# The last 27 of 128 first keys' experts computed densely, the other picks gathered with bounds, V products by groups of 32 columns

**Profile.** One profiled execution on the slowest core, in us unless ns is written; L12 is line 12 of the kernel. 1 busy time (PEld: TensorE's weight loads), 2 busy tenths in 40 slices (PEclk: granted clock), 3 DMA queues, 4 the chain that ended last, 5 costly groups with the idle time before them and its releaser, 6 DMA issues. The chain is left out here.

```text
span 3578.6 us, 48388 instructions
## 1 busy us (share of the span) xinstructions
PE 3166.0 (88%) x19430; PEld 2380.5 (67%) x19430; DVE 2148.9 (60%) x3254; ACT 1133.4 (32%) x1839; POOL 731.4 (20%) x623
## 2 busy tenths in 40 slices
PE   8999889998787788888888779999997889998999
PEld 8984489997232244334433226998996789997889
DVE  5599865447556555555555545546886745666554
ACT  4383444342111111121111103333453344353453
POOL 0012100005455544444444451000000000000000
PEclk9999999999999999999999999999997889999999
DMA  6544344367999999999999995665440045644344
GB/s 231 182 154 135 130 130 160 112 241 302 420 420 420 420 419 419 419 420 419 419 420 419 420 420 197 194 199 164 130 142 30 3 130 173 176 137 142 118 130 165
DMA packets 172246, 884.13 MB, mean 247 GB/s; under 512 B 22800, under 2 KB 25360, under 8 KB 104960
## 3 DMA queue, kind: packets, MB, share of 16 engines
q0 software_dynamic: 75888, 546.87, 36.9%
q1 hardware_dynamic: 93456, 330.35, 27.8%
q10 hardware_dynamic: 2688, 3.90, 0.9%
HBM read 873.99 MB, written 7.05 MB: 246 GB/s over the span
## 5 line engine op out<-in xcount | busy, mean ns | idle before, releaser
L394 DVE TENSOR_TENSOR held_trailing<-weight_ring,held_leading 128x1024 fp32r<-128x1024 f32 x440 | 537.0, 1226 | 423.7 <-ACT held_leading L389 420.7
L389 ACT ACTIVATE held_leading<-weight_ring 128x1024 fp32r<-128x1024 f32 x440 | 463.9, 1058 | 714.2 <-PE lin_in_acc L560 204.5
L2447 PE MATMUL gather_banks<-one_store,gather_spread 128*128 128x512 f32 x1120 | 514.6, 604 | 148.4 <-DMA one_store<-in_peer_v,gather_index 148.4
L2602 DVE SCALAR_TENSOR_TENSOR one_store<-one_store,gather_inv_col,gather_hn 128x2048 f32<-128x2048 f32 x140 | 329.2, 2351 | 315.4 <-DMA one_store<-in_peer_u,gather_index 315.4
L2447 PE MATMUL gather_banks<-gather_expert_rows,gather_spread 128*128 128x512 f32 x896 | 412.5, 606 | 107.0 <-DMA gather_expert_rows<-in_peer_v,gather_index 107.0
L2447 PEld LDWEIGHTS gather_banks<-one_store,gather_spread 128*128 128x128 f32 x1120 | 205.0, 191 | 450.1 <-issue 409.2
L2602 DVE SCALAR_TENSOR_TENSOR gather_expert_rows<-gather_expert_rows,gather_inv_col,gather_hn 128x2048 f32<-128x2048 f32 x116 | 272.7, 2351 | 251.1 <-DMA gather_expert_rows<-in_peer_u,gather_index 251.1
L2447 PEld LDWEIGHTS gather_banks<-gather_expert_rows,gather_spread 128*128 128x128 f32 x896 | 164.8, 191 | 345.6 <-issue 315.1
L2378 POOL DMA_INDIRECT one_store<-in_peer_u,gather_index x140 | 223.5, 1597 | 425.2 <-PE gather_banks L2447 302.6
L2522 ACT ACTIVATE gather_spread<-consts,gather_coef 128x128 f32<-128x128 f32 x252 | 83.7, 392 | 658.7 <-DVE gather_coef L2540 466.5
L560 PE MATMUL lin_out_acc<-lin_out_parts,held_leading 128*128 128x256 f32 x1280 | 234.7, 286 | 12.3 <-DVE held_trailing L394 6.5
(11 more groups left out here) (723 smaller groups left out, 6250.4 us busy)
## 6 DMA issues: line engine op xcount, KB each, us to landing
weight_ring<-in_w_in SPq DMA_DIRECT2D x176, 512.0 KB, 3.5
weight_ring<-in_w_out SPq DMA_DIRECT2D x112, 512.0 KB, 3.6
weight_ring<-in_w_att SPq DMA_DIRECT2D x64, 512.0 KB, 4.2
weight_ring<-in_w_gate SPq DMA_DIRECT2D x40, 512.0 KB, 3.5
weight_ring<-in_w_key SPq DMA_DIRECT2D x32, 512.0 KB, 3.5
weight_ring<-in_w_value SPq DMA_DIRECT2D x32, 512.0 KB, 3.4
weight_ring<-in_w_query SPq DMA_DIRECT2D x32, 512.0 KB, 3.5
weight_ring<-in_w_o SPq DMA_DIRECT2D x32, 512.0 KB, 4.4
```

The lines of the kernel that those rows point to most:

```text
L389: self.nc.scalar.activation(leading, x, ACT.Copy).then_inc(self.led, 1)
L394: return self.nc.vector.tensor_tensor(trailing, x, leading.bitcast(F32), ALU.subtract)
L2447: mm = nc.tensor.matmul(total[:, q], spread[:, turn_of[i] % spreads], row_at(n)[:, q * WIDE:(q + 1) * WIDE], start=pick == 0, stop=pick == ...
L2602: v.scalar_tensor_tensor(out=row_at(n), in0=row_at(n), scalar=inv[:, t:t + 1], in1=hn[:, t], op0=ALU.mult, op1=ALU.mult, accum_out=dots[:, ...
```

**Starting point.**

| what | before |
|---|---|
| median of 3 runs | 3581.76 us (3581.04 to 3584.54) |
| profiled execution, span | 3578.6 us |
| expert stage: first gather issued, last V products | 831.3 us, from 2177.4 us |
| PE, DVE, ACT, POOL busy | 3166.0, 2148.9, 1133.4, 731.4 us |
| software DMA queue (the gathers) | 546.87 MB, 36.9% of 16 engines' span |

**Reference program.**

```python
# h: normed tokens (256, 2048); 8 heads, two sets of 128 keys each, 16384 = 128 * 128 experts
# s1, s2 = scores of the two halves of a head's query against its keys
# the 16 best (first, second) pairs of each head by s1 + s2; weight = softmax over the 16
expert = first * 128 + second                      # 8 * 16 = 128 picks a token
dots   = einsum(h, peer_u[expert])                 # one row of 2048 of U for each pick
coef   = gelu_tanh(dots) * weight
x      = x + einsum(coef, peer_v[expert])          # one row of 2048 of V for each pick
```

**Patch.** The experts with a first key of 101 to 127 are not gathered. 27 plain tiles of transposed U and 27 of V (1.05 MB each) are loaded in the same ring of 9 buffers; TensorE multiplies each of them by all 256 tokens. Gates are built from one-hot rows of the second key and weights on the first key by small products. The gathers have a bound, so that rows at or over it are skipped. The V gathers use indices crossed between partitions, so that one tile holds 4 picks of 32 tokens; 4 tiles are multiplied together, each into its own 32 output partitions. V follows U by 20 picks, searches take 6 dots a unit and not 16, and the memory attention's products come after pick 207. Core of the diff (the helpers that cross coefficients and indices, and the moves of buffers, are left out):

```diff
+DENSE = 27
+KEPT = PEER_KEYS - DENSE
+QUARTER = P // 4
...
-    per, lag, slots, spreads = 8, 12, ROW_SLOTS, 8
+    slots, lag = ROW_SLOTS, TOPK + 4
-    order = [x for n in range(total_picks + lag) for x in (("u", n), ("v", n - lag)) if 0 <= x[1] < total_picks]
+    first_at = {4 + 3 * j: j for j in range(DENSE)}
+    second_at = {140 + 66 * j // DENSE: j for j in range(DENSE)}
+    for step in range(steps):
+        order += [("u", step)] if step < total_picks else []
+        order += [("d", first_at[step])] if step in first_at else []
+        order += [("e", second_at[step])] if step in second_at else []
+        order += [("v", step - lag)] if step >= lag else []
...
+        def slot_comes_free(eng, n):
+            kind_before, i_before = order[before_it[n]]
+            if kind_before == "u":
+                eng.wait_ge(dotted, i_before + 1)
+            elif kind_before == "d":
+                eng.wait_ge(dense_made, i_before + 1)
+            elif kind_before == "e":
+                eng.wait_ge(dense_used, i_before + 1)
+            else:
+                eng.wait_ge(added, i_before // 4 + 1)
...
+                        ins = nc.gpsimd.indirect_dma_start(row_at(n), None, table, rows, bounds_check=KEPT * P - 1, oob_is_err=False)
...
+                def multiply_first(j):      # 16 products of 128x256 with mem, the normed tokens
+                    for c in range(DC):
+                        mm = nc.tensor.matmul(dense_sums, row_at(n)[:, c * P:(c + 1) * P], mem[:, c], start=c == 0,
+                                              stop=c == DC - 1, skip_group_check=True)
+                def multiply_second(j):     # 8 products of 128x512
+                    for t in range(TILES):
+                        for q in range(4):
+                            mm = nc.tensor.matmul(banks[:, 4 * t + q], dense[:, j, t * P:(t + 1) * P], row_at(n)[:, q * WIDE:(q + 1) * WIDE],
+                                                  start=t == 1 and j == 0, stop=t == 0 and j == DENSE - 1, skip_group_check=True)
+                def add_rows(g):
+                    for j in range(4):
+                        lands(pe, at["v", 4 * g + j])
+                    for q in range(4):
+                        for j in range(4):
+                            mm = nc.tensor.matmul(banks[QUARTER * j:QUARTER * j + QUARTER, 4 * t + q], spread[:, unit % 2, 4 * j + u],
+                                                  row_at(at["v", 4 * g + j])[:, q * WIDE:(q + 1) * WIDE], start=g == 0,
+                                                  stop=g == groups - 1, skip_group_check=True)
+                    mm.then_inc(added, 1)
+                for step in range(steps):
+                    ahead_of(step)           # searches' scores, crossings, gates, memory attention
+                    if step in first_at:
+                        multiply_first(first_at[step])
+                    if step in second_at:
+                        multiply_second(second_at[step])
+                    if step >= lag and (step - lag) % 4 == 3:
+                        add_rows((step - lag) // 4)
...
-                    v.scalar_tensor_tensor(out=row_at(n), in0=row_at(n), scalar=inv[:, t:t + 1], in1=hn[:, t],
-                                           op0=ALU.mult, op1=ALU.mult, accum_out=dots[:, t, pick:pick + 1]).then_inc(dotted, 1)
+                    v.scalar_tensor_tensor(out=product[:], in0=row_at(n), scalar=inv[:, t:t + 1], in1=hn[:], op0=ALU.mult, op1=ALU.mult,
+                                           accum_out=dots[:, t, pick:pick + 1]).then_inc(dotted, 1)
```

More of the change, by code:

```diff
@@ L2009, in __init__ @@
         self.acc, self.sums, self.upright = banks, banks[:, 0], banks[:, 1]
-        self.inverse_row = InverseRoot(k.nc, s, SEQ, "row", [narrow[:, c] for c in range(4)])
+        self.inverse_row = InverseRoot(k.nc, s, SEQ, "row", narrow[0:4])
         self.squared, self.summed, self.featured, self.row_made, self.turned, self.col_made, self.evicted, self.scaled = (
@@ L2233, in search @@
         chosen, at, raw, wheref, row, col = self.chosen, self.at, self.raw[:, u % 2], self.wheref, self.row, self.col
-        hit_a, hit_b, first, second = self.hit_a, self.hit_b, self.first, self.second
+        hit_a, hit_b, number = self.hit_a, self.hit_b, self.number[:, u % 2]
+        t, mine = self.place(u)
+        first, second = (x[:, t, mine] for x in self.place_of)
         def then(ins):
@@ L2284, in search @@
         dve.wait_ge(step, at_row)
-        counted(v.tensor_reduce(first[:], hit_a, AX.X, ALU.add))
+        counted(v.tensor_reduce(first, hit_a, AX.X, ALU.add))
         dve.wait_ge(step, at_col)
[L2287 to L2290, removed]
+        then(v.tensor_reduce(second, hit_b, AX.X, ALU.add))
+        then(v.scalar_tensor_tensor(out=number, in0=first, scalar=float(PEER_KEYS), in1=second, op0=ALU.mult, op1=ALU.add))
+        v.tensor_copy(self.index[:, t, mine], number).then_inc(self.picked, 1)
+        yield
     def finish(self, dve, u):
@@ L2299, in finish, with searches @@
         dve.wait_ge(self.step, self.counted(v.tensor_scalar(self.weight[:, t, mine], raw, self.inv[:, 0:1], None, ALU.mult)))
+        v.scalar_tensor_tensor(out=self.kept[:, t, mine], in0=self.place_of[0][:, t, mine], scalar=KEPT - 0.5,
+                               in1=self.weight[:, t, mine], op0=ALU.is_lt, op1=ALU.mult).then_inc(self.finished, 1)
+    def searches(self, dve):
+        for u in range(1, self.UNITS):
+            yield from self.search(dve, u)
+        self.finish(dve, self.UNITS - 1)
+        yield
@@ new lines, with __init__, turn, copy @@
+class GatesOfExperts:
+    TOKENS = 8
+    GROUPS = SEQ // TOKENS
+    def __init__(self, k, s, choice, act, banks, hot, weighed, turned, bank):
+        self.k, self.choice, self.act, self.banks, self.bank = k, choice, act, banks, bank
+        self.hot, self.weighed, self.turned = hot, weighed, turned
+        self.gate_turned, self.gate_copied, self.built, self.gated, self.applied, self.gate_step = (
+            s.sem(f"gates_{x}") for x in ("turned", "copied", "built", "gated", "applied", "step"))
+    def turn(self, pe, t):
+        c = self.choice
+        pe.wait_ge(c.finished, PEER_HEADS * (t + 1))
+        for n, x in enumerate((*c.place_of, c.weight)):
+            mm = self.k.nc.tensor.transpose(self.bank[:, n * P:(n + 1) * P], x[:, t], self.k.const("ident"))
+        mm.then_inc(self.gate_turned, 1)
+    def copy(self, act, t):
+        act.wait_ge(self.gate_turned, t + 1)
+        self.k.nc.scalar.activation(self.turned[t], self.bank[:, 0:3 * P], ACT.Copy).then_inc(self.gate_copied, 1)
+    def build(self, dve, g):
+        k, v, n = self.k, self.k.nc.vector, self.TOKENS
+        t, at = divmod(g * n, P)
+        first, second, weight = (self.turned[t][:, x * P + at:x * P + at + n] for x in range(3))
+        spread = lambda x, width: x.unsqueeze(2).to_broadcast([P, n, width])
+        count = k.const("time")
+        dve.wait_ge(self.gate_copied, t + 1)
+        if g >= 2:
+            dve.wait_ge(self.gated, g - 1)
+        v.tensor_tensor(self.hot[:, g % 2], count[:, 0:PEER_KEYS].unsqueeze(1).to_broadcast([P, n, PEER_KEYS]),
+                        spread(second, PEER_KEYS), ALU.is_equal)
+        here = self.weighed[:, g % 2]
+        v.tensor_tensor(here, count[:, KEPT:PEER_KEYS].unsqueeze(1).to_broadcast([P, n, DENSE]), spread(first, DENSE),
+                        ALU.is_equal).then_inc(self.gate_step, 1)
+        dve.wait_ge(self.gate_step, g + 1)
+        v.tensor_tensor(here, here, spread(weight, DENSE), ALU.mult).then_inc(self.built, 1)
+    def place(self, g):
+        return self.banks[:, (g // 2) % 2].rearrange("p (t j) -> p t j", j=QUARTER)
+    def on_tensor(self, pe, g):
+        pe.wait_ge(self.built, g + 1)
+        if g % 2 == 0 and g >= 4:
+            pe.wait_ge(self.applied, g // 2 - 1)
+        for n in range(self.TOKENS):
+            mm = self.k.nc.tensor.matmul(self.place(g)[:, (g % 2) * self.TOKENS + n, 0:DENSE], self.hot[:, g % 2, n],
+                                         self.weighed[:, g % 2, n], start=True, stop=True, skip_group_check=True)
+        mm.then_inc(self.gated, 1)
+    def apply(self, dve, pair):
+        dve.wait_ge(self.gated, 2 * pair + 2)
+        n = 2 * self.TOKENS
+        here = self.act[:, :, pair * n:(pair + 1) * n]
+        gates = self.place(2 * pair)[:, :, 0:DENSE].rearrange("p t j -> p j t")
+        self.k.nc.vector.tensor_tensor(here, here, gates, ALU.mult).then_inc(self.applied, 1)
@@ L2316, in gathered_experts @@
-    alone = [i for i in range(total_picks) if i not in late]
-    turn_of = {i: n for n, i in enumerate(alone)}
     early = (4, 5, 6, 7, 8)
@@ L2330, in gathered_experts @@
+        dense = s.sb("dense", [P, DENSE, SEQ])
         row_at = lambda n: store[:, slot_of[n]] if slot_of[n] < 5 else more[:, slot_of[n] - 5]
-        index, weight = s.sb("index", [P, TILES, PICKS], U32), s.sb("weight", [P, TILES, PICKS])
```

(150 more changed lines are left out.)

335 lines of the change are left out of this document (175 added, 160 removed).

**Estimate beforehand.** The prediction took the expert stage as DMA-bound before, with the 135 us saving lost to batched V releases; +150, +30, +20 and -10 us summed to +190, discounted to +120, giving 3700 us, range 3470 to 3810.

**Outcome.** Change in run time: +15.0%.

| what | before | after |
|---|---|---|
| median | 3581.4 us (3578.35 to 3584.54, 4 runs) | 4118.62 us (4117.73 to 4119.13, 4 runs) |
| ratio | | 1.1502, 95% interval 1.1486 to 1.1519 |
| profiled span | 3578.6 us | 4116.4 us |
| expert stage, start of the first dot to start of the last V product | 838.2 to 2180.5 us | 835.9 to 2721.2 us |
| software DMA queue | 546.87 MB | 487.81 MB |

The stage got 543 us longer while its DMA moved 59 MB less; the whole loss of 537 us lies there. The bound does skip rows: 54 plain tiles of 1.05 MB were added and the total still fell, so 115.7 MB, 110 tiles' worth or 21.5% of the 512 gathers, were not moved.

A forecast was written before the change was run, and what follows sets the result against it.

The forecast's parts named there:

- four V buffers come free together: Expert stage's nine-buffer ring: release only after the fourth V tile is multiplied keeps the DMA from running at its pace.
- A saving of 54 tiles, 135 us of DMA work: Expert stage: 108 of 512 gathered tiles go, 54 plain ones come, so 135 us less DMA work.
- the length of one turn: Expert stage, per four picks: 19 to 20 us, or 24 to 26 us in stretches with dense tiles.
- the forecast's sum of +190 us: Whole change: dense stretches +150 us, gates +30, thinner start +20, shorter tail -10, before any discount.
- the product of four V tiles: TensorE, expert stage: four V tiles multiplied together cost about 4 us.
- From issue to the first landed tile: DMA after a group's release: issue and latency 5 us, with 4.1 us for half a tile unqueued.
- The five further tiles: Rest of a turn in the expert stage: five tiles landing at 2.0 us each.
- Two tiles in flight: DMA queue while a V group is multiplied: only two tiles, 4 us of transfers, are in flight.
- With a dense tile between, one: DMA queue at a group's release: with a dense tile between, only one tile is in flight.
- I discount this sum, since the stalls may overlap.: Last step of the forecast: the sum of +190 us is cut to +120 us.
- TensorE can pay for the dense products: TensorE, expert stage: four V tiles cost about 4 us together, leaving room for dense products of about 7 us, 54 times.
- The way to the other side: Expert stage stays bound by bytes: 135 us less about 35 us gives 3480 us; chance of faster 0.37.

**Why the prediction was right in direction and wrong in size.**

The measured time is 4118.6 us; the forecast was 3700 with a range up to 3810.

- **Main cause: four V buffers come free together, and GpSimd issues in order into a ring of nine.** The forecast said that the gather nine places after a group's first V tile would wait for the whole group, with at most two tiles in flight, and that the DMA would then not keep its pace. Right, and shown: in the changed kernel the DMA fell to 20 GB/s while four V tiles were multiplied, and its share to 0.61 to 0.67 from 1.01. Issuing the four V gathers of a group one behind the other, with nothing else changed, gave 3636.6 us, 482 of the 537 us back. Multiplying and releasing each V tile alone gave 3617.9 us, though TensorE then had more to do (busy 290.5 of 300 us).
- **A saving of 54 tiles, 135 us of DMA work.** Right in bytes (59 MB less, 21.5% of gathered rows skipped), but it was worth nothing, because the DMA was no longer what set the pace. With the queue kept full (new order and a tenth buffer) the kernel took 3587.1 us, so even then it was spent again.
- **The step that failed in size: the length of one turn, put at 19 to 20 us for four picks without dense tiles and at 24 to 26 us with them.** Measured were 24.7 us and 31.0 us. Some 5 us too little in each of 57 turns are about 290 of the some 350 us by which the stage's growth of 543 us exceeds the forecast's sum of +190 us (an estimate from these means); what dense tiles and gates add to a turn was near the forecast (6.3 against about 5 us, and 4 against about 3 us).
- **The terms of that turn,** in the one that begins at 1766 us and lasts 24.3 us: the product of four V tiles was put at 4 us and took 5.65, since TensorE was at half clock (0.50, 1.2 GHz) after 18.7 us of idling; 0.8 us from its end to the next gather's issue had no term. From issue to the first landed tile was put at 5 us and took 5.7. The five further tiles were put at 2.0 us each and landed every 2.4 us. The engines did move bytes at the forecast's pace in that time, 395 GB/s or 2.0 us for a tile of 0.81 MB, but for the two tiles behind as well, so the group's last V tile landed when 92% of the turn's bytes had been moved. Two tiles in flight were thus worth 0.54 MB, about 1.3 us of transfers and not the 4 us of the forecast. In the turns with a dense tile the product took 3.64 us, as forecast, and what came instead was a wait: the V products started 0.1 to 8.8 us after the last V tile had landed, 3.7 us on average over the 23 such turns whose landings the trace has, since TensorE was still multiplying a dense tile. The page "DMA: Bandwidth & Descriptors" of the Trainium skill, section "Anatomy of one DMA — SWDGE (gpsimd) path", gives 2.0 us plus bytes over 436 GB/s for one such DMA, an estimate of 4.4 us for a whole tile. The 5.7 us measured here, with seven gathers behind it, are longer.
- **"With a dense tile between, one" in flight.** Right for 29 of the 32 groups that had a dense tile among their V tiles; three had two dense tiles and none in flight. A tenth buffer alone, one tile more in flight at each release, gave 129 us back (3989.6 us), 2.0 us for each of 64 groups. V gathered crosswise and multiplied by fours without any dense tile or gate took 3898.7 us, 318 us over the kernel before; the dense tiles and gates brought another 220 us while saving bytes.
- **"I discount this sum, since the stalls may overlap."** The forecast cut its sum of +190 us to +120 us with these words. This step was wrong outright. The stalls are turns of one closed loop, each beginning when the last has ended (the next gather goes out 0.8 us after the product, and the next product waits for it), so they add up. The undiscounted +190 us was nearer, and still too small.
- **TensorE can pay for the dense products.** Right. With most of them left out (about 340 us of TensorE's work) the kernel took 4064.6 us, only 54 less; V products that ran at half clock more often took back some 50 us of the gain.
- **The way to the other side**, that two tiles in flight keep the engines fed and the stage stays bound by bytes, did not happen: the DMA share was 0.61 to 0.67. It had been given a chance of 0.37.

**What to carry to other kernels.**

When buffers are released in batches, find the oldest buffer of the batch in the issue order and count the transfers between the batch's last member and the first issue that needs that buffer. If they last less than the batch's work plus the time from issue to landing, the transfers run dry once a batch, and every term of that loop adds up. Count what those transfers still have to move when the last member lands, not their number: here two tiles in flight were two thirds of one tile. Then issue the members of a batch next to each other, or release them singly. Here a saving of 135 us in transfers was worth nothing while the queue ran empty. A stage in which no engine and no DMA is full is a reason to look for such a loop.

**What the runs showed of the hardware.**

- In the changed kernel a row over the bound of an indirect gather still left a packet, but of 4 bytes and 9 ns, where a row of 8 KB took 309 ns (median). The page of the profile shows packets under 512 B rise from 22800 to 37792, by 14992; 115.7 MB that were not moved are 14120 rows of 8 KB.
- Four products into separate groups of 32 output partitions did run at once: 32 records of 512 columns in 3.6 us, where one V tile in the kernel before, multiplied into all 128 partitions, took 3.7 us with 8 records. The Trainium skill says so in "TensorEngine Tiling (Array Packing)", section "Key Properties" (tiles of the array work independently), and the trace agrees.
- Packets of 8 KB took 315 ns on average in the kernel before, with a full queue (99 of 100 at most 324 ns). In every kernel with crosswise V gathers the median was 309 ns, but the mean rose to 326 to 337 ns, even where few gaps were left; in the changed kernel and in the one that releases each V tile alone about one in twenty took over 450 ns. What makes them slow was not tried.
- Leaving work out of TensorE slowed the rest of its work: the mean record of the V products went from 742 to 846 ns, and the mean granted clock from 0.866 to 0.824, when most of the dense products between them were gone.
